# Two head-paired attentions: how the softmax inverses reach the outputs, the order of copies and exponentials, one later wait, one other bank order

## The edit

Four things are done. (1) The inverses of a group are first widened by VectorE to [128 queries, 2 units, 128] in SBUF (the new dve_widen), each head's inverse repeated 64 times; TensorE then turns the two 128x128 squares, in place of the four products of a broadcast inverse with the identity (which the trace shows as eight instructions). The new buffer lies where an earlier stage keeps its squares. (2) ScalarE copies the inverses (act_inverse) between the two exponentials of an even step, where it used to do so at the start of the odd step after it, and the copy of the second head's turned probabilities goes ahead of the second exponential. (3) TensorE's wait for B's values goes from before the scores of unit 3 to the first values product. (4) The tiles of "wo3" take the banks in the order 1, 2, 3, 0 in place of 0, 1, 2, 3 ("cg" before it has 1, 2, 3, 0 already). The rest renames a signal.

```diff
@@ -189,6 +189,7 @@
     stat = sb("statistics", [P, len(NORMS) + 2, 8])
     rowvec = sb("rowvec", [1, 16])
     djunk = nc.alloc_sbuf_tensor_at("diff_squares", [P, 2, P], F32, offset=base[0])
+    inv_wide = nc.alloc_sbuf_tensor_at("inv_wide", [P, 2, P], F32, offset=base[0])
     lamrow = sb("lamrow", [1, 4, DIFF_DH])
     modT = sb("mod_T", [P, 2, 24, 2])
     R0 = base[0]
@@ -490,6 +491,7 @@
     p_copied_act = signal("p_copied_act", halves)
     p_inverted = signal("p_inverted", pairs)
     p_weighted = signal("p_weighted", outs)
+    p_widened = signal("p_widened", outs)
     p_inv_copied = signal("p_inv_copied", outs)
     p_attended = signal("p_attended", outs)
 
@@ -613,7 +614,7 @@
     in_ring("vB", 1, lambda u: [kv_taken("B", 1)], (6,))
     in_ring("wo2", 8, by_table("wo2"), (0, 1, 2))
     for name, n in (("u0", 4), ("u1", 4), ("dq", 4), ("dk", 4), ("dv", 12), ("cg", 4), ("wo3", 8)):
-        in_ring(name, n, by_table(name), dict(dk=TWO, dv=(1, 3), cg=(1, 2, 3, 0)).get(name, (0, 1, 2, 3)))
+        in_ring(name, n, by_table(name), dict(dk=TWO, dv=(1, 3), cg=(1, 2, 3, 0), wo3=(1, 2, 3, 0)).get(name, (0, 1, 2, 3)))
 
     def ring_bank(name, u):
         return BANK[name, u]
@@ -2442,6 +2443,8 @@
         tiles = sorted(first & second) + sorted(first ^ second)
         PE.wait_ge(*p_copied_dve(x_, 2 * g + 1, 1))
         PE.wait_ge(*p_copied_act(x_, 2 * g + 1, 1))
+        if (x_, g) == ("E", 0):
+            PE.wait_ge(*v_taken("B"))
         if g >= 2:
             PE.wait_ge(*p_attended(x_, g - 2))
         for n, k in enumerate(tiles):
@@ -2451,12 +2454,9 @@
             for s in range(2):
                 PE.matmul(ps[s * HEAD:(s + 1) * HEAD, b * 512 + lo:b * 512 + hi], u0["v"](k, s),
                           probsT[s][g % 2][:, k, lo:hi], start=n == 0, stop=n == len(tiles) - 1, skip_group_check=True)
-        PE.wait_ge(*p_inverted(x_, 2 * g + 1))
+        PE.wait_ge(*p_widened(x_, g))
         for n in range(2):
-            inv = pair_stats(2 * g + n)[2]
-            for s in range(2):
-                ins = PE.matmul(ps[s * HEAD:(s + 1) * HEAD, b * 512 + (2 + n) * P:b * 512 + (3 + n) * P],
-                                inv[:, s:s + 1].to_broadcast([P, HEAD]), ident[:])
+            ins = PE.transpose(bank(b, P, (2 + n) * P), inv_wide[:, n, :], ident[:])
         ins.then_inc(*p_weighted.by(x_, g))
         yield
 
@@ -2491,15 +2491,19 @@
                             ACT.Copy).then_inc(*p_copied_act.by(x_, p, s))
 
         for p in range(n + 3):
-            if p >= 5 and p % 2:
-                act_inverse((p - 5) // 2, x_, us)
             if 1 <= p <= n:
                 copy(p - 1, 0)
+            if p > n and p % 2 == 0:
+                act_inverse((p - 4) // 2, x_, us)
             if p < n:
                 u = us[p]
                 neg_max, total, _, esink = pair_stats(p)
                 before(p)
                 for s in range(2):
+                    if s and p >= 4 and p % 2 == 0:
+                        act_inverse((p - 4) // 2, x_, us)
+                    if s and p:
+                        copy(p - 1, 1)
                     ACTE.wait_ge(*p_maxed(x_, p, s))
                     if p >= 4:
                         ACTE.wait_ge(*p_inverted(x_, p - 4))
@@ -2508,10 +2512,10 @@
                     if "sink" in u:
                         ins = ACTE.activation(esink[:, s:s + 1], u["sink"][s], ACT.Exp, bias=neg_max[:, s:s + 1])
                     ins.then_inc(*p_exped.by(x_, p, s))
-            if 1 <= p <= n:
+            if p == n:
+                act_inverse((p - 4) // 2, x_, us)
                 copy(p - 1, 1)
             yield
-        act_inverse(n // 2 - 1, x_, us)
 
     def dve_maximum(x_, p, u, s, probs):
 
@@ -2539,6 +2543,8 @@
         for p in range(n + 3):
             if p >= 5 and p % 2:
                 dve_out((p - 5) // 2, x_, us)
+            if 3 <= p <= n + 1 and p % 2:
+                dve_widen((p - 3) // 2, x_)
             if p < n:
                 before(p)
                 dve_maximum(x_, p, us[p], 0, probs)
@@ -2547,8 +2553,6 @@
                 u = us[p - 1]
                 _, total, inv, esink = pair_stats(p - 1)
                 DVE.wait_ge(*p_exped(x_, p - 1, 1))
-                if p >= 5:
-                    DVE.wait_ge(*p_weighted(x_, (p - 5) // 2))
                 if "sink" in u:
                     dve_step(DVE.tensor_tensor(total, total, esink, ALU.add))
                     dve_after()
@@ -2559,6 +2563,16 @@
                 copy(p - 1, 1)
             yield
         dve_out(n // 2 - 1, x_, us)
+
+    def dve_widen(g, x_):
+
+        DVE.wait_ge(*p_inverted(x_, 2 * g + 1))
+        if g:
+            DVE.wait_ge(*p_weighted(x_, g - 1))
+        at = 48 + 16 * (g % 2)
+        inv = small[:, at:at + 16].rearrange("p (n e) -> p n e", n=2)[:, :, 4:6]
+        DVE.tensor_copy(inv_wide[:].rearrange("p n (s d) -> p n s d", s=2),
+                        inv.unsqueeze(3).to_broadcast([P, 2, 2, HEAD])).then_inc(*p_widened.by(x_, g))
 
     def dve_out(g, x_, us):
 
@@ -2615,8 +2629,6 @@
                 PE.wait_ge(*freed_dve("qB", 3))
             if p == 2:
                 pe_turn_values("B", 6)
-            if p == 3:
-                PE.wait_ge(*v_taken("B"))
             if p == 24:
                 PE.wait_ge(*keys_crossed("B"))
                 PE.wait_ge(*roped("B", 3))
```

More of the change, by code:

```diff
@@ L554, in build @@
     convolved = signal("convolved", range(CT))
-    conv_summed = signal("conv_summed", [0])
+    conv_summed = signal("conv_summed", ["values", "squares"])
     mean_set = signal("mean_set", [0])
@@ L559, in build @@
     ln_squared = signal("ln_squared", range(CT))
-    ln_summed = signal("ln_summed", [0])
     ln_rms = signal("ln_rms", [0])
@@ L3016, in pe_ln_beside @@
                 ins = PE.matmul(bank(1), ones[:], yc[:, t, :], start=t == 0, stop=t == CT - 1)
-            ins.then_inc(*conv_summed.by(0))
+            ins.then_inc(*conv_summed.by("values"))
         if p == 9:
@@ L3023, in pe_ln_beside @@
                                     stop=t == CT - 1, skip_group_check=True)
-            ins.then_inc(*ln_summed.by(0))
+            ins.then_inc(*conv_summed.by("squares"))
     def act_ln_mean():
-        ACTE.wait_ge(*conv_summed(0))
+        ACTE.wait_ge(*conv_summed("values"))
         ACTE.activation(mean[:], bank(1), ACT.Copy, scale=1.0 / 512).then_inc(*mean_set.by(0))
@@ L3040, in act_ln_root @@
         ACTE.preload_act_table(ACT.Sqrt)
-        ACTE.wait_ge(*ln_summed(0))
+        ACTE.wait_ge(*conv_summed("squares"))
         ACTE.activation(statistics("ln")[0], bank(3, NB), ACT.Sqrt, scale=1.0 / 512, bias=eps).then_inc(*ln_rms.by(0))
```

## The program it belongs to

```python
def gqa_attend(q, k, v, bias=None, sink=None):
    s = jnp.einsum("bqhgd,bkhd->bhgqk", q, k, preferred_element_type=jnp.float32) * ATTN_SCALE
    if bias is not None:
        s = s + bias
    if sink is not None:
        sink_col = ...
        p = jax.nn.softmax(jnp.concatenate([s, sink_col], axis=-1), axis=-1)[..., :-1]
    else:
        p = jax.nn.softmax(s, axis=-1)
    return jnp.einsum("bhgqk,bkhd->bqhgd", p.astype(v.dtype), v)
```

```python
    y_lat = jnp.concatenate([oc, od * jax.nn.silu(dg)], axis=-1) @ w_out
```

## Baseline

| what | us |
|---|---|
| time, median of 3 | 1784.94 |
| the profiled execution: its time / its span | 1788.04 / 1786.7 |
| TensorE busy / VectorE / ScalarE over the span | 1720.4 / 976.3 / 741.6 |
| attention A, 1138 to 1242 (104 us): TensorE / VectorE / ScalarE busy | 96.92 / 62.82 / 64.58 |
| attention B, 1242 to 1330 (88 us): the same | 77.22 / 57.50 / 58.18 |
| most of attention D, 1625 to 1690 (65 us): the same | 62.46 / 36.19 / 38.14 |
| rest, 1690 to 1786.7 (96.7 us): the same | 85.58 / 48.12 / 39.68 |
| probability turns (line 2433), x528, mean of one | 0.287 |
| spreading matmuls (line 2458), x256, median of one | 0.273 |

### Its profile

How to read it: one execution, slowest core, us unless ns; L and a number is a source line. 1 busy time by engine, 2 the same in 40 slices (tenths; PEclk the granted TensorE clock), 3 DMA queues, 4 the chain that set the end, 5 groups by cost and what they waited for, 6 DMA issues and landing times.

```text
span 1786.7 us, 24827 instructions
## 1 busy us (share of the span) xinstructions
PE 1720.4 (96%) x9530; PEld 1383.8 (77%) x9530; DVE 976.3 (55%) x1992; ACT 741.6 (42%) x1465; POOL 642.0 (36%) x272
## 2 busy tenths in 40 slices
PE   8999999899999999999999999999889999999997
PEld 6889777688878888888788876655568887896676
DVE  4797445532222465555791415566643667985563
ACT  5222355543233454444324441466743225225553
POOL 3877232253344454444646122100003233521142
PEclk9999999999999999999999999999999999999999
DMA  8656221142224233333663121100002442321031
GB/s 237 187 144 182 72 71 48 50 127 60 83 83 142 72 101 99 95 94 92 203 180 92 60 90 36 36 1 1 2 1 60 130 128 70 95 71 32 29 91 51
DMA packets 255155, 156.30 MB, mean 87 GB/s; under 512 B 6017, under 2 KB 250942, under 8 KB 255038
## 3 DMA queue, kind: packets, MB, share of 16 engines
q1 hardware_dynamic: 251518, 147.12, 28.2%
q10 hardware_dynamic: 3520, 7.60, 1.2%
HBM read 152.60 MB, written 2.10 MB: 87 GB/s over the span
## 4 chain that ended last, share of the span: by engine, by line
PE 84%; DVE 6%; issue 4%; ACT 3%; SPq 1%; POOL 1%; DMA 1%; ACTq 0%; DVEq 0%
PE ps L786 67%; PE ps L2422 3%; PE ps L2433 2%; PE ps L2452 2%; POOL w_lo L767 1%; PE ps L1554 1%; DVE mod_sums L1503 1%; PE ps L1570 1%; PE ps L1518 1%; DVE mod_sums_odd L1503 1%; DVE probs L2524 1%; SPq L1168 1%; PE ps L1562 1%; PE ps L2458 1%; PE ps L2170 1%
## 5 line engine op out<-in xcount | busy, mean ns | idle before, releaser
L767 POOL TENSOR_TENSOR w_lo<-w_raw,w_hi 128x1024 fp32r<-128x1024 f32 (+1 forms) x220 | 586.5, 2671 | 1069.7 <-ACT w_hi L708 1069.4
L786 PE MATMUL ps<-h_hi,w_lo 128*128 128x512 f32 x1088 | 434.0, 399 | 10.7 <-POOL w_lo L767 3.0
L786 PE MATMUL ps<-h_hi,w_hi 128*128 128x512 f32 x1088 | 425.0, 391 | 0.0
L786 PE MATMUL ps<-h_lo,w_hi 128*128 128x512 f32 x1088 | 424.6, 390 | 0.0
L786 PEld LDWEIGHTS ps<-h_hi,w_lo 128*128 128x128 f32 x1088 | 204.9, 188 | 60.4 <-issue 6.0
L708 ACT ACTIVATE w_hi<-w_raw 128x1024 fp32r<-128x1024 f32 (+1 forms) x220 | 228.6, 1045 | 37.9 <-PE ps L786 20.2
L786 PEld LDWEIGHTS ps<-h_hi,w_hi 128*128 128x128 f32 x1088 | 204.6, 188 | 43.9
L786 PEld LDWEIGHTS ps<-h_lo,w_hi 128*128 128x128 f32 x1088 | 205.0, 188 | 41.2 <-issue 1.4
L2507 ACT ACTIVATE probs<-probs,small 128x512 f32<-128x512 f32 (+3 forms) x128 | 93.7, 733 | 24.7 <-DVE small L2524 21.9
L2433 PE MATMUL ps<-ident,probs 128*128 128x128 f32 x528 | 85.6, 287 | 15.1 <-ACT probsT L2490 7.0
L2433 PEld LDWEIGHTS ps<-ident,probs 128*128 128x128 f32 x528 | 56.2, 142 | 53.7 <-issue 31.1
(11 more groups left out here) (424 smaller groups left out, 3288.3 us busy)
## 6 DMA issues: line engine op xcount, KB each, us to landing
w_raw<-in_w_in SPq DMA_DIRECT2D x56, 512.0 KB, 5.3
mod_raw<-in_mod_w SPq DMA_DIRECT2D x24, 1024.0 KB, 5.9
w_raw<-in_w_up SPq DMA_DIRECT2D x44, 512.0 KB, 3.8
w_raw<-in_od_w_in SPq DMA_DIRECT2D x28, 512.0 KB, 3.8
w_raw<-in_ev_w_in SPq DMA_DIRECT2D x20, 512.0 KB, 3.8
w_raw<-in_w_down SPq DMA_DIRECT2D x16, 512.0 KB, 4.2
w_raw<-in_w_mem_kv SPq DMA_DIRECT2D x8, 512.0 KB, 4.1
w_raw<-in_w_attn_branch SPq DMA_DIRECT2D x8, 512.0 KB, 4.0
```

Of the source, the lines that this page charges most:

```text
L767: POOL.tensor_tensor(wlo[:, p, 0:n], raw[:, p, 0:n], f(whi[:, p, 0:n]), ALU.subtract).then_inc(*chunk_lo.by(c))
L786: ins = PE.matmul(out, l, r, start=first and n == 0, stop=last and n == 2)
```

## On the chip

The edit saved 1.0% of the run time.

The changed kernel took 1768.76 us (median of 4 runs, 1767.58 to 1771.88) beside 1784.74 us for the kernel before: 16 us less by the medians. The ratio of the times is put at 0.9897, 95% interval 0.9874 to 0.992; the two medians give 0.991, inside that interval. The profiled execution of the changed kernel took 1771.88 us, span 1770.6 us. Lines of kernel.py move by one, and behind the changed functions by 4 to 14.

The account below looks back on a forecast made before the run. TensorE was taken to pace the attentions, VectorE close behind. Spreading 4.8 + waits 5 + values 2 + last projection 1.2 = 13 us, less half a us for handshakes, gave 1772.5 us, range 1766.5 to 1779.

Parts of the forecast that it names:

- TensorE paces the attentions, so its saved time counts nearly in full.: Attentions: TensorE sets the pace, VectorE close behind; spreading the inverses saves 0.15 us for each of 32 groups, 4.8 us.
- The waits, "5 us together over both attentions": First two attentions: VectorE's waits for ScalarE's inverses (10.1, 7.4 us) and TensorE's for turned probabilities (6.8) shrink, gaining 5 us.
- only a few us of waits to win: Attentions: TensorE busy 96.9 of 104, 77.2 of 88 and 62.5 of 65 us, so waits offer little.
- The widening copy costs 0.3 to 0.4 us and fits into freed time.: VectorE in the attentions: the new copy, 0.3 to 0.4 us, fits where VectorE had waited for ScalarE's copy of the inverses.
- The strongest counter-case of the prediction: Attentions: widening and later second exponential lengthen VectorE's loop of maxima by 0.4 us a group or more; 1789 us, slower 0.03.
- Waiting for B's values at their first use, 2 us.: Values wait: TensorE's stop of 2.2 us moves behind a block of scores and a turn that fill it, gaining 2 us.
- The bank order, 1.2 us.: Last projection: starting at bank 1 avoids the 1.83 us wait; last operand some 0.6 us late; 1.2 us gained.
- Attention D.: Last attention, TensorE busy 62.5 of 65 us: only its groups' share of the spreading gain, 0.15 us a group.
- Half a us off for new handshakes.: Whole change: half a us subtracted from the 13 us sum of gains for new handshakes.

## Review

### Why the prediction was right in its direction and too small

The main cause of the 16 us is the order of ScalarE's work in the two attentions of the even layer, A and B, where 15.1 of them lie. Before, ScalarE copied the turned probabilities behind its second exponential and the inverses after that, VectorE's product waited for those inverses, and the maximum of the next unit stood behind the product. Putting both copies ahead of the second exponential, alone on the kernel before, took 7.5 us off the stretch of attentions A and B (189.6 to 182.2 us; ratio of times 0.9952, interval 0.9935 to 0.9968). The new spreading of the inverses alone (widened on VectorE, then two transposes in place of eight matmuls on TensorE) moved nothing (190.3 us; ratio 0.9995, 0.9984 to 1.0006). Both together, without the two small parts, took 11.3 us off it (178.3 us). The last 3.8 us there come from the later wait for B's values.

The forecast was 12.5 us, and two of its terms were too small: the waits of the two attentions, and the wait for B's values.

- **TensorE paces the attentions, so its saved time counts nearly in full.** This held only after the reordering. Forecast were 0.15 us for each group of two units (a unit is a pair of heads by 128 queries), 3.6 us for the 24 groups of A and B. With the new orders in place the shorter spreading was worth 3.9 us there (178.4 us with the old spreading put back, 174.5 without). The size came out right in part by luck: the spreading and the turn behind it became 0.22 us shorter a group, more than forecast, TensorE's busy time fell by 4.6 us, and 0.8 us of that came back as idle time. On the old orders nothing was gained: TensorE was busy 4.2 us less and idle 4.8 us more, and the stretch grew by 0.65 us. A TensorE that is busy 96.9 of 104 us looked like the limit, but the loop through ScalarE and VectorE was as long.
- **The waits, "5 us together over both attentions".** This is the step that was mis-sized most. The two orders gave 7.5 us in A and B alone, and undoing either of them in the changed kernel cost more than the whole term: 7.4 us for the inverses copied late, 5.9 us for the turned probabilities copied last. The prediction had both mechanisms and named both waits. It gave no working for the 5 us and held that there were "only a few us of waits to win"; the chain showed a loop of exponentials, copies, product and maximum, and with that loop shortened TensorE's idle time in A and B fell by 7.0 us (17.9 to 10.8).
- **The widening copy costs 0.3 to 0.4 us and fits into freed time.** It takes 0.28 us, and in the changed kernel the maximum behind it still waits 0.72 us for its scores in the step that was looked at. Right, as long as the copy of the inverses is early: with the copy late, the widening stood in front of the maximum and VectorE waited 23.5 us in all for the inverses, where it had waited 17.5 us before the change. The strongest counter-case of the prediction was that widening and later exponential lengthen VectorE's loop and eat all gains. On the old orders the widening did eat all that the spreading saved; in the changed kernel it did not. The later second exponential was not tried by itself.
- **Waiting for B's values at their first use, 2 us.** Mis-sized too: with the wait put back the stretch of A and B was 3.8 us longer. The stop itself is 2.2 us, as the prediction read it. What it left out is TensorE's clock: behind the stop the granted clock fell (mean 0.57 over the next 4 us, in place of 1.00), and the same scores and turns took 3.97 us in place of 2.36, 1.6 us more. All four profiled versions with the early wait show this fall (the kernel before, the same with only the new spreading or only the new orders, and the changed kernel with the wait put back), and none of the four with the late wait does.
- **The bank order, 1.2 us.** Right in size and mechanism: the wait of 1.83 us at the start is gone, one of 0.60 us before the last operand is new, and the stage is 1.2 us shorter (96.97 us with the old order put back, 95.78 us with the new one). The profiled execution of the changed kernel shows 0.5 us only (96.49), because its clock fell at the very end.
- **Attention D.** The forecast gave it 1.2 us for its 8 groups and none of the waits. The profiled execution shows 64.33 us before and 63.99 after. Part of the gain is hidden by TensorE's clock, told in the last section: the same code of D ran 60.97 us in an execution at full clock, 3.0 us less. In the kernel before, the fall cost about 1.5 us by its longer scores, turns and values products (2.01, 1.04 and 1.57 us on the chain, where 1.06, 0.59 and 1.45 are usual). So an estimate for D at full clock is 62.8 us before and 61.0 after, a gain of 1.8 us.
- **Half a us off for new handshakes.** No run shows this term.

The gains as measured were thus waits at least 7.5 us for 5, values 3.8 for 2, spreading in A and B 3.9 for 3.6, and bank order 1.2 for 1.2.

The Trainium skill, "Perfetto Trace Analysis", section "Transposes", asks that logical transposes be done in TensorE's transpose mode and not as ordinary matmuls. The trace agrees as to TensorE's own time, two instructions for eight and 0.22 us a group on the chain, though no run parts the mode from the wider squares, and the time of the kernel did not follow until the orders were changed (ratio 0.9995). The same page, section "Optimization Strategy", advises to take the gaps of the engine in question and to find out what makes it wait; here that reading has to go on through the other engines, since the waits behind the 7.5 us were in good part VectorE's for ScalarE.

### What to carry to other kernels

Where three engines hand each other small pieces, follow the chain of waits once round the loop before pricing anything: an engine that is 90% busy can still be paced by a loop of equal length through the others, and then work taken off it is worth nothing until the loop is shortened. In an engine's fixed order, put the short copies that others wait for ahead of the long operation that is only read later. And test parts in both directions, undone in the new kernel and done alone in the old one: here the same spreading was worth 3.9 us one way and minus 0.65 us the other. A stop of TensorE can cost more than its own length: here 2.2 us of standing still were followed by 1.6 us lost at the lower clock, so look at the granted clock behind each stop before pricing it.

### What the runs showed of the hardware

TensorE's granted clock fell in two places of the attentions, once behind a stop and once without one.

The first is at the start of attention A, in the four profiled versions that wait for B's values before the scores of unit 3, the fourth one. With this wait put back in the changed kernel, TensorE was busy 0.85 of the 3.41 us ahead of those scores at a clock of 1.00, and then had a mean clock of 0.57 over 3.97 us of work without a gap, part of it at half, its lower level of 1.2 GHz (0.50 from 1144.58 to 1146.58 us). In the changed kernel it was busy 3.82 of 3.86 us in the same place and kept 1.00.

The second: the granted clock fell to half in the middle of attention D, in six of the eight profiled executions (kernels before and after among them), within stretches of 4 to 8 us. The windows of the kernel after and of the version with the values wait and the bank order put back, whose code for D is the same:

```profile
1630.00:1638.00 8.00, 8.00 (x42) 6.10 (x42) 1.79 (x6) 1.14 (x4) 0.00 (x0) 0.57 0.10 20
```

```profile
1629.00:1637.00 8.00, 8.00 (x70) 6.59 (x68) 3.50 (x13) 3.57 (x10) 0.00 (x0) 1.00 0.10 25
```

In the same 8 us TensorE got through 42 matmuls at a mean clock of 0.57 and 70 at 1.00; D as a whole took 63.99 us and 60.97 us. Ahead of the fall TensorE had not stood still: it was busy 3.50 of 3.50 us from 1625 to 1628.5 at full clock, then came the 32 matmuls of one column each that sum the squares, and the clock fell among them, so that they took 4.72 us on the chain and not the 3.47 us that they took in the other seven executions. In the kernel before it fell only behind them (clock 0.57 from 1648 to 1652 us). What sets it off, and why two executions were spared (D took 60.97 and 61.69 us there), stays open: each kernel was profiled once.

The page "TensorE: Matmul & The Clock Gate" of the Trainium skill, section "Part 4: PE-mode transpose", gives about 275 ns for a 128x128 transpose inside a kernel; the turns of probabilities here have a median of 273 ns before the change, so the trace agrees. A run of them is quicker than that: four took 0.59 us on the chain.
